# Delta rule's head norms: finished heads turned in pairs, squared and summed along the free axis by ScalarE

**Profile.** How to read it: one execution, slowest core, us unless ns; L and a number is a source line. 1 busy time by engine, 2 the same in 40 slices (tenths; PEclk the granted TensorE clock), 3 DMA queues, 4 the chain that set the end, 5 groups by cost and what they waited for, 6 DMA issues and landing times.

```text
span 1217.0 us, 22534 instructions
## 1 busy us (share of the span) xinstructions
PE 1203.1 (99%) x7966; PEld 1102.4 (91%) x7966; DVE 940.6 (77%) x1623; ACT 749.3 (62%) x1214; POOL 89.5 (7%) x103
## 2 busy tenths in 40 slices
PE   9999999999999999999999999999999999999998
PEld 8899999988888999999888889988888999888887
DVE  7576788988876789777888867888876777888853
ACT  6455656777654678467777555666654666666642
POOL 4661000000000002510000000000000000000000
PEclk9999999999999999999999999999999999999999
DMA  9544545655664444104555743555663423555731
GB/s 356 178 140 150 212 168 174 213 175 199 213 228 151 138 166 169 58 36 146 202 202 175 255 165 122 202 190 182 222 231 138 147 95 131 181 200 179 260 113 35
DMA packets 48279, 209.86 MB, mean 172 GB/s; under 512 B 3382, under 2 KB 4804, under 8 KB 43732
## 3 DMA queue, kind: packets, MB, share of 16 engines
q1 hardware_dynamic: 46864, 204.96, 48.0%
q10 hardware_dynamic: 1348, 4.01, 0.9%
HBM read 207.86 MB, written 1.10 MB: 172 GB/s over the span
## 4 chain that ended last, share of the span: by engine, by line
PE 87%; DVE 9%; ACT 2%; issue 2%; DMA 0%; DVEq 0%; ACTq 0%
PE main L2082 25%; PE main L2084 13%; PE main L2388 12%; PE main L2055 7%; PE main L2057 7%; PE main L2056 7%; PE main L2390 7%; DVE w_lo L1102 3%; DVE cy L1547 2%; PE side L2188 1%; PE main L2547 1%; PE side L2431 1%; PE side L2162 1%; PE main L2431 1%; PE main L2722 1%
## 5 line engine op out<-in xcount | busy, mean ns | idle before, releaser
L1102 DVE TENSOR_TENSOR w_lo<-raw,w_hi 128x1024 fp32r<-128x1024 f32 (+3 forms) x365 | 467.7, 1290 | 8.3 <-ACT w_hi L571 7.1
L2082 PE MATMUL main<-xg,w_hi 128*128 128x512 f32 x1328 | 464.7, 393 | 0.9 <-DVE w_lo L1102 0.8
L571 ACT ACTIVATE w_hi<-raw 128x1024 fp32r<-128x1024 f32 (+2 forms) x363 | 402.5, 1110 | 79.4 <-PE main L2057 59.6
L2084 PE MATMUL main<-xg,w_lo 128*128 128x256 f32 x1328 | 372.4, 280 | 0.0
L2082 PEld LDWEIGHTS main<-xg,w_hi 128*128 128x128 f32 x1328 | 249.3, 188 | 58.6 <-issue 1.1
L2084 PEld LDWEIGHTS main<-xg,w_lo 128*128 128x128 f32 x1328 | 249.5, 188 | 0.0
L2388 PE MATMUL main<-h_both,w_hi 128*128 128x512 f32 x682 | 237.2, 391 | 0.4
L2390 PE MATMUL main<-h_both,w_lo 128*128 128x256 f32 x682 | 192.3, 282 | 0.0
L2055 PE MATMUL main<-xg,w_hi 128*128 128x256 f32 (+1 forms) x656 | 190.3, 290 | 1.0 <-issue 0.6
L2057 PE MATMUL main<-xg,w_hi 128*128 128x256 f32 (+1 forms) x656 | 184.8, 282 | 0.0
L2056 PE MATMUL main<-xg,w_lo 128*128 128x256 f32 (+1 forms) x656 | 184.8, 282 | 0.0
(11 more groups left out here) (470 smaller groups left out, 1677.7 us busy)
## 6 DMA issues: line engine op xcount, KB each, us to landing
raw<-in_w_gu_a SPq DMA_DIRECT2D x44, 1024.0 KB, 5.2
raw<-in_w_gu_b SPq DMA_DIRECT2D x44, 1024.0 KB, 5.2
raw<-in_w_down_a SPq DMA_DIRECT2D x16, 1408.0 KB, 6.1
raw<-in_w_down_b SPq DMA_DIRECT2D x16, 1408.0 KB, 6.1
raw<-in_w_in SPq DMA_DIRECT2D x15, 1024.0 KB, 5.3
raw<-in_w_in_a SPq DMA_DIRECT2D x13, 1024.0 KB, 5.2
raw<-in_w_gates SPq DMA_DIRECT2D x4, 1024.0 KB, 5.1
raw<-in_w_up SPq DMA_DIRECT2D x4, 1024.0 KB, 5.3
```

The lines of the kernel that those rows point to most:

```text
L571: act.activation(w_hi[:, u % RING, 0:n], raw[:, s % RAW, u % 2, 0:n], ACT.Copy).then_inc(hi_ready, 1)
L1102: return dve.tensor_tensor(dst, src, hi.bitcast(F32), ALU.subtract)
L2082: pe.matmul(bank[:, :], piece(w_hi, u, k), xg[:, :, k, 0:SEQ], start=k == 0, stop=k == KC - 1, skip_group_check=True)
L2084: ins = pe.matmul(bank[:, 0:SEQ], piece(w_lo, u, k), xs_hi[:, k], start=False, stop=k == KC - 1, skip_group_check=True)
```

**Timings so far.**

| | before |
|---|---|
| time, median of 3 runs (range) | 1218.56 us (1218.47 to 1218.59) |
| time of the profiled execution | 1218.77 us |
| span of the profiled execution | 1217.0 us |
| busy: TensorE, VectorE, ScalarE, GpSimd | 99%, 77%, 62%, 7% |
| chain that ended last | TensorE 87%, VectorE 9%, ScalarE 2%, issue 2% |
| granted TensorE clock, mean | 0.999 of full speed |

**Computes.**

```python
def l2_norm(x):
    xf = x.astype(jnp.float32)
    return (xf * lax.rsqrt(jnp.sum(xf * xf, axis=-1, keepdims=True) + EPS)).astype(x.dtype)

def gated_deltanet(qkv, gate, b_raw, a_raw, conv_w, A_log, dt_bias, out_gain):
    b, s, _ = qkv.shape
    qkv = jax.nn.silu(causal_depthwise_conv(qkv, conv_w))
    q, k, v = (t.reshape(b, s, A_HEADS, A_HEAD_DIM) for t in jnp.split(qkv, 3, axis=-1))
    q = l2_norm(q) * A_HEAD_DIM ** -0.5
    k = l2_norm(k)
    ...
    o = chunked_gated_delta_rule(q, k, v, beta, g).astype(qkv.dtype)
```

**Change tried.** After every second unit from 5 to 15, TensorE transposes the two halves (128 tokens each) of two finished key or query tiles into one bank, with tokens on the partitions. ScalarE then squares each 128x128 piece out of the bank, with the sum along the free axis collected by `accum_out`. The two banks are used in turn, so the gram products use their three banks in another order, and the waits ahead of the first three of them change.

```diff
         def gram_bank(h):
-            return (side[3], side[1], side[0])[h % 3]
+            return (side[3], side[0], side[1])[h % 3]
+
+        def sums_bank(p):
+            return (side[3], side[0])[p % 2]
 ...
-                if 1 <= t <= 12:
-
-                    act.wait_ge(csilu, t)
-                    if t > 4:
-                        act.wait_ge(csum, t - 4)
-                    act.activation(csq[:, (t - 1) % 4, :], kqv[:, t - 1, :], ACT.Square).then_inc(csq_ready, 1)
+                if t in range(5, 16, 2):
+
+                    p = (t - 5) // 2
+                    act.wait_ge(turned_n, p + 1)
+                    if p > 0:
+                        act.wait_ge(csum, p)
+                    for i in range(4):
+                        n, c = 2 * p + i // 2, i % 2
+                        ins = act.activation(csq[:, i, 0:P], sums_bank(p)[:, i * P:(i + 1) * P], ACT.Square,
+                                             accum_out=sums[:, c, n:n + 1])
+                    ins.then_inc(csum, 1)
 ...
                 if t == 12:
 
-                    dve.wait_ge(csum, 6)
-                    dve.tensor_scalar(sums[:, :, 0:6], side[3][:, 0:12].rearrange("p (c h) -> p c h", c=2), EPS, None,
-                                      ALU.add).then_inc(sums_ready, 1)
+                    dve.wait_ge(csum, 3)
+                    dve.tensor_scalar(sums[:, :, 0:6], sums[:, :, 0:6], EPS, None, ALU.add).then_inc(sums_ready, 1)
 ...
                 if t == 16:
 
-                    dve.wait_ge(csum, 12)
+                    dve.wait_ge(csum, 6)
                     dve.wait_ge(col_act, 1)
-                    dve.tensor_scalar(sums[:, :, 6:12], side[0][:, 0:12].rearrange("p (c h) -> p c h", c=2), EPS, None,
-                                      ALU.add).then_inc(sums_ready, 1)
+                    dve.tensor_scalar(sums[:, :, 6:12], sums[:, :, 6:12], EPS, None, ALU.add).then_inc(sums_ready, 1)
 ...
-                if 4 <= t < 16:
-
-                    if t == 4:
+                if t in range(5, 16, 2):
+
+                    p = (t - 5) // 2
+                    if p == 0:
                         pe.wait_ge(root_ready, NORM["mix_a"] + 1)
-                    n = t - 4
-                    sums_to = side[3] if n < 6 else side[0]
-                    pe.wait_ge(csq_ready, n + 1)
-                    for c in range(2):
-                        ins = pe.matmul(sums_to[:, c * 6 + n % 6:c * 6 + n % 6 + 1], csq[:, n % 4, c * P:(c + 1) * P],
-                                        ones[:, 0:1], start=True, stop=True)
-                    ins.then_inc(csum, 1)
+                    if p >= 2:
+                        pe.wait_ge(csum, p - 1)
+                    pe.wait_ge(csilu, 2 * p + 2)
+                    for i in range(4):
+                        ins = pe.transpose(sums_bank(p)[:, i * P:(i + 1) * P], kqv[:, 2 * p + i // 2, chunks[i % 2]],
+                                           ident)
+                    ins.then_inc(turned_n, 1)
 ...
                     if h == 0:
-                        pe.wait_ge(sums_ready, 1)
+                        pe.wait_ge(csum, 5)
                     elif h == 1:
+                        pe.wait_ge(csum, 6)
+                    elif h == 2:
                         pe.wait_ge(kt_done, 1)
-                    elif h == 2:
-                        pe.wait_ge(sums_ready, 2)
```

More of the change, by code:

```diff
@@ L382, in program @@
         low_half, normed = sem("low_half"), sem("normed")
-        conv0, conv_done, csilu, csq_ready, csum = (
-            sem("conv0"), sem("conv_done"), sem("csilu"), sem("csq_ready"), sem("csum"))
+        conv0, conv_done, csilu, turned_n, csum = (
+            sem("conv0"), sem("conv_done"), sem("csilu"), sem("turned_n"), sem("csum"))
         gate_silu, tap_done = sem("gate_silu"), sem("tap_done")
@@ L884, in _ @@
                 if t == 17:
-                    act.wait_ge(csum, 12)
+                    act.wait_ge(csum, 6)
                     act.activation(k_odd[64:P, :, :], mem_k[64:P, 0, :, :], ACT.Copy).then_inc(k_moved, 1)
@@ L1992, in _ @@
                 gp.memset(v_pad_a[i][:, :, 64:P], 0.0).then_inc(k_padded, 1)
-            gp.wait_ge(csum, 12)
+            gp.wait_ge(csum, 6)
             gp.memset(k_odd[0:64, :, :], 0.0).then_inc(k_padded, 1)
```

**Estimate beforehand.** The prediction took VectorE's chain, waiting for ScalarE's first tap, to bound the stage, with TensorE only keeping pace with the weight ring. Added ScalarE work of 1.0 + 3.0 = 4.0 us gave 1222.5 us; it predicted 1222.4 us, range 1219.8 to 1224.8 us.

**Effect.** The kernel needs nearly the same time, 0.2% more.

| | before | after |
|---|---|---|
| time, median of 15 runs (range) | 1218.49 us (1218.30 to 1218.65) | 1220.95 us (1220.68 to 1221.44) |
| time of the profiled execution | 1218.77 us | 1220.95 us |
| span of the profiled execution | 1217.0 us | 1219.2 us |
| busy: TensorE, VectorE, ScalarE | 1203.1, 940.6, 749.3 us | 1201.0, 941.6, 750.0 us |

The change costs 2.46 us: the ratio after to before is 1.002, with a 95% interval from 1.0014 to 1.0027. TensorE has 2.1 us less to do and ScalarE 0.7 us more, so the totals of busy time tell nothing of the loss.

A forecast was written before the change was run, and what follows sets the result against it.

The forecast's parts named there:

- The chain goes through VectorE and ScalarE's tap, not through TensorE: Ahead of the block inversion, VectorE stands still three times for ScalarE's first tap: 3.45, 1.86 and 0.41 us.
- the saving on TensorE: Twelve sums of about 0.4 us leave, six transpose groups of about 0.5 us come: net 2 us, mostly off the path.
- The other three groups are taken up by ScalarE's waits for VectorE: Outside steps 5, 13 and 15, ScalarE waits about 0.7 us for VectorE, which takes up the surplus of squares.
- The gram products' new waits fall inside the delay: TensorE's new waits for the sixth pair, at the gram products, fall inside the 4.0 us delay from ScalarE.
- A group of squares costs about 1.5 us: On ScalarE, four accumulating 128-column squares with their reads, every second step, take about 1.5 us; an old square 0.42 us.
- The sum: ScalarE's extra work: 1.0 us in step 5 plus 3.0 us in steps 13 and 15, 4.0 us, no later slack.
- within 0.2%: Whole-kernel time stays within 0.2% of the kernel before; chance 0.17.
- slower by over 0.2%: Whole-kernel time rises by more than 0.2% over the kernel before; chance 0.74.

**Why the prediction was right, and by how much it was off.**

The main cause of the measured 2.46 us is ScalarE's place in the chain. The change puts groups of four squares on ScalarE in every second step. In steps 5, 13 and 15 ScalarE already works all but without a gap, and VectorE stands waiting for the first tap of the convolution that ScalarE makes at the end of that work. There each added microsecond moves VectorE, and VectorE's chain leads without a gap to the block inversion. The taps came 0.58, then 1.44, then 2.47 us late, and the end 2.46 us. With three of the four squares left out in these three steps the kernel took 1218.58 us, beside 1218.40 us before; with nothing but eight unused squares added to the kernel before in the same steps it took 1220.88 us, beside 1218.38 us.

- **The chain goes through VectorE and ScalarE's tap, not through TensorE**, which is 99% busy. Right. With nine of the twelve old sums given back to TensorE in the changed kernel the time was 1221.06 us, 0.11 us more. And the kernel before with the eight added squares, whose TensorE does 2.1 us more than that of the changed kernel, took the same time as the changed one: the saving on TensorE, which the forecast put at 2 us and off the path, was worth nothing.
- **The other three groups are taken up by ScalarE's waits for VectorE.** Right. With three of the four squares left out in steps 7, 9 and 11 the time was 1221.09 us, no better than the 1220.95 us of the changed kernel.
- **The gram products' new waits fall inside the delay.** Right for this change. TensorE's wait grew from 0.5 to 2.1 us and VectorE never had to wait for it. With the changed kernel's gram products in the old order of banks the wait was 2.9 us in the profiled execution, which took 1220.92 us, the time of the changed kernel; seven of eleven runs took about 0.6 us more. But the slack has an end: with the second gram product held back until TensorE had stood for 5.4 us, the time rose by 3.45 us. VectorE was on time at the gram products even then; it lost the time further on, waiting 4.5 us in all for a projection that had started late and run for about 4 us at the lower clock.
- **A group of squares costs about 1.5 us.** This is the step that missed: a group measured 1.00 us. The prediction took 1.27 us for four 128-column activations (the decay's, `dec<-spread,cols`) and added half of a 0.19 us read of the accumulator for each square; written out, these terms give about 1.65 us and not 1.5 us. The 1.27 us also hold a tail of 0.1 us that overlaps the next instruction: from start to start the four take 1.16 us. And that row was not the nearest one. The trace of the kernel before also has 128-column activations that read a bank (`k_dec<-side,cols`), as the new squares do:

```profile
445.02 0.51 ACT L881 ACTIVATE v_pad_a<-mem_v 128x128 f32<-128x128 f32 x2
445.43 1.05 ACT L571 ACTIVATE w_hi<-raw 128x1024 fp32r<-128x1024 f32 x1
...
469.87 0.87 ACT L893 ACTIVATE k_dec<-side,cols 128x128 f32<-128x128 f32 x3
470.62 1.06 ACT L571 ACTIVATE w_hi<-raw 128x1024 fp32r<-128x1024 f32 x1
```

  Three of them take 0.75 us from start to start, 0.25 us each. They take a column of factors and have no accumulator to read. The new squares have the read and no column, and repeat every 0.25 us too: the read starts 0.15 us after its square, and the next square 0.10 us after the read. VectorE: DVE Perf Modes in the Trainium skill, section The TRN2 errata, gives ScalarE 224 cycles plus one per column from SBUF (the on-chip memory outside the banks) and 172 plus one from PSUM (the banks); at its 1.2 GHz this is an estimate of 0.29 us and 0.25 us for 128 columns. Taken as distances from start to start, these agree with the decay's activations (0.29 us) and with the squares (0.25 us), but not with the two copies out of SBUF in the lines above, which repeat every 0.21 us. The decay's activations also take a column of biases, which the squares do not. So the rows do not show that the kind of memory makes the difference, and no run separates the two.
- **The sum.** Forecast 1.0 + 1.5 + 1.5 = 4.0 us; measured 0.58 + 0.86 + 1.03 = 2.47 us. With the measured group the prediction's own terms give 1.00 - 0.42 = 0.58 us for step 5, which is what was lost there (0.89 us from SiLU to the table load before, 1.47 us after), and 1.00 us for each of steps 13 and 15. The 0.86 us at step 13 is 1.00 us less a gap of 0.14 us ahead of the next step's SiLU that was there before and closed. So 1220.95 us lies in the lower half of the range of 1219.8 to 1224.8 us, and the 1222.4 us were 1.45 us too high. The measured change is 0.20%, with an interval of 0.14% to 0.27%: it is clearly slower, but the runs do not decide between "within 0.2%" and "slower by over 0.2%", to which the forecast gave 0.17 and 0.74.

**What to carry to other kernels.**

Price work that moves between engines by the step in which it lands: the same 2.25 us of squares was worth 2.4 us in three steps and nothing in three others. Look in the timeline for the engine that stands still, take its releaser, and see how far back that releaser has worked without a gap; everything that is added inside that stretch counts in full. And take the price of a short instruction from start to start, from the row that is nearest in memory and operands: here three activations out of a bank, in the trace of the kernel before, had the 0.25 us, though with a column of factors in place of the read.

**What the runs showed of the hardware.**

- On ScalarE an activation over 128 columns of a bank repeats every 0.25 us, both with the accumulator and its read (1.00 us for four) and with a column of factors and no read (0.75 us for three). The read shows as 0.19 to 0.22 us, but the next square starts 0.09 to 0.10 us after it began. Out of SBUF the distance was 0.29 us with a column of biases and 0.21 us for a plain copy.
- TensorE's granted clock fell in some executions and not in others after nearly the same idle stretch. After 2.1 us without work the profile of the changed kernel shows 1.00 throughout, and after 2.9 us so does that with the old order of banks. The kernel before with eight added squares, after 2.2 us, shows 0.52 to 0.50 from 474 to 477 us. The kernel with squares cut in steps 7, 9 and 11, after 2.1 us, shows 0.52 from 473 to 476 us (time 1221.18 us, so it cost little there):

```profile
470.00:473.00 3.00, 0.87 (x6) 0.67 (x5) 2.71 (x6) 2.99 (x14) 0.52 (x1) 0.91 0.23 31
473.00:476.00 3.00, 3.00 (x16) 3.00 (x16) 2.24 (x6) 3.00 (x8) 0.00 (x0) 0.52 0.84 318
476.00:480.00 4.00, 4.00 (x37) 4.00 (x36) 3.93 (x10) 3.15 (x6) 0.52 (x1) 1.00 0.00 0
```

- The VectorE product that opens the inversion (`inv_c<-n_lo,const`, 128x384) took 2.17 us before and in the changed kernel, 1.06 us in the kernel before with eight added squares, and 0.56 us with the gram product held back. In the last, GpSimd's multiplication of `kqv` by `spread` had already finished. In the other three the product began at 489.19, 491.47 and 492.57 us, while GpSimd's ran, and ended 0.42 or 0.43 us after it, whenever it had begun. The timeline of GpSimd in the changed kernel:

```profile
491.38 1.83 POOL L2012 TENSOR_TENSOR kqv<-kqv,spread 128x768 f32<-128x768 f32 x1
```

SBUF — State Buffer in the Trainium skill, section SBUF: two separate sides, says that a VectorE operation with two SBUF inputs and a GpSimd operation that reads SBUF take a shared port pair in turn, each for its whole length. That is in line with these rows; no run here was made to test it.
